# Last pass of an MLP: squares and sums of the next layer's norm issued earlier, and the next layer's first projections reordered

### What does this kernel compute?

```python
for l in range(DEPTH):            # DEPTH = 2, D_MODEL = 1024, 2048 latent + 256 context tokens a core
    h = modulate(rmsnorm(x, norm1_g[l]), sh1, sc1)      # x * rsqrt(mean(x*x)) * g, scaled and shifted
    y = token_mixers(h @ w_in[l], ...)  # A: RG-LRU (conv, gates, GeLU branch), B: GLA (low-rank decay), C: mLSTM (gates)
    x = x + g1 * (y @ w_out[l])
    x = x + g2 * sq_relu_mlp(modulate(rmsnorm(x, norm2_g[l]), sh2, sc2), mlp_w1[l], mlp_w2[l])
return rmsnorm(x, final_g)
```

### Which lines change?

The squares of the last pass of layer 0 are issued by ScalarE in the order in which the second products give the blocks, not in the slots. TensorE sums blocks 0 to 5 behind block 23 of the last quarter and blocks 6 and 7 in the slot, in banks 2 and 3. In layer 1 the low-rank, gate-column and first RG-LRU input projections of chunks 0 to 2 come ahead of those of chunks 3 and 4, with banks 4 to 7 for low-rank results and gate columns. Layer 0's order of projections stays.

```diff
+    def s1_bank(l, p, s):
+        return 2 + s if p == len(PASSES[l]) - 1 else 4 + s
+    def lr_bank(l, c):
+        return 4 + c % 3 if l else c % 4
...
+            ahead = range(3) if l else range(5)
+            for c in ahead:
+                low_rank(c)
             e.wait_ge(*d_w24.at(l))
-            take(3, v_lr, 'pre', l)
-            for t in range(NCH):
-                inst = chain(ps(3 * 512 + t * 24, 24), [(HT[:, k, t * 128:(t + 1) * 128], W24[:, k, :]) for k in range(8)])
-            inst.then_inc(*pe_lr.up('pre', l))
+            take(7 if l else 3, v_lr, 'pre', l)
+            for c in ahead:
+                gate_columns(c)
+            if l:
+                lru_in(0, ahead)
+                for c in (3, 4):
+                    low_rank(c)
+                for c in (3, 4):
+                    gate_columns(c)
...
-            lru_in(0)
+            lru_in(0, (3, 4) if l else range(5))
             lru_gate_branch(0)
...
+            def sums1(p, s, ks):
+                t0, n, _ = passes[p][2][s]
+                e.wait_ge(*a_mlp.at('sq1' if ks[-1] == 7 else 'sq1a', l, p, s))
+                for k in ks:
+                    inst = e.matmul(ps(s1_bank(l, p, s) * 512, n), lhsT=ONESb, rhs=Y[:, k, t0:t0 + n], start=(k == 0), stop=(k == 7))
+                return inst
...
                     if f == 9:
                         for s, (t0, n, _) in enumerate(passes[p][2]):
-                            e.wait_ge(*a_mlp.at('sq1', l, p, s))
+                            if p == len(passes) - 1:
+                                sums1(p, s, range(6, 8)).then_inc(*pe_mlp.up('s1', l, p, s))
+                                continue
...
+                        if f == 23 and q == 3 and l < DEPTH - 1 and p == len(passes) - 1:
+                            for s in range(ns):
+                                take(s1_bank(l, p, s), a_mlp, 'ln1', l, p, s)
+                                sums1(p, s, range(6))
...
-                    if f < 8:
+                    if f < 8 and p < len(passes) - 1:
                         for s in range(ns):
                             squares('1', p, s, [f])
...
+                elif l < DEPTH - 1:
+                    for k in range(8):
+                        for s in range(ns):
+                            squares('1', p, s, [k])
```

More of the change, by code:

```diff
@@ L493, in tensor_program, with low_rank, gate_columns, lru_in @@
             e.wait_ge(*d_wl.at(l))
-            for c, (t0, n, _) in enumerate(CHUNKS):
+            def low_rank(c):
+                t0, n, _ = CHUNKS[c]
                 e.wait_ge(*h_ready(l, c))
-                take(c % 4, v_lr, 'lr', l, c)
-                chain(ps(c % 4 * 512, n, np_=16), proj(Wl, 16, c)).then_inc(*pe_lr.up('lr', l, c))
-            e.wait_ge(*d_w24.at(l))
-            take(3, v_lr, 'pre', l)
-            for t in range(NCH):
-                inst = chain(ps(3 * 512 + t * 24, 24), [(HT[:, k, t * 128:(t + 1) * 128], W24[:, k, :]) for k in range(8)])
-            inst.then_inc(*pe_lr.up('pre', l))
+                b = lr_bank(l, c)
+                take(b, v_lr, 'lr', l, c)
+                chain(ps(b * 512, n, np_=16), proj(Wl, 16, c)).then_inc(*pe_lr.up('lr', l, c))
+            def gate_columns(c):
+                for t in tiles_of(c):
+                    inst = chain(ps((7 if l else 3) * 512 + t * 24, 24), [(HT[:, k, t * 128:(t + 1) * 128], W24[:, k, :]) for k in range(8)])
+                if c == 4:
+                    inst.then_inc(*pe_lr.up('pre', l))
+            def lru_in(a, cs=range(5)):
+                e.wait_ge(*d_wx[a].at(l))
+                for c in cs:
+                    t0, n, _ = CHUNKS[c]
+                    take(c, v_ga, 'cv', l, a, min(c + 1, 4), 3)
+                    chain(XP[:, t0:t0 + n], proj(Wx[a], 128, c)).then_inc(*pe_ga.up('x', l, a, c))
+            ahead = range(3) if l else range(5)
+            for c in ahead:
+                low_rank(c)
+            e.wait_ge(*d_w24.at(l))
+            take(7 if l else 3, v_lr, 'pre', l)
[7 more added lines that the diff above has]
+                    gate_columns(c)
             if l == 0:
                 ada(1)
[L506 to L510, removed]
             turn_ = [0]
@@ L804, in after @@
                         for s, (t0, n, _) in enumerate(passes[p][2]):
-                            e.wait_ge(*a_mlp.at('sq1', l, p, s))
+                            if p == len(passes) - 1:
+                                sums1(p, s, range(6, 8)).then_inc(*pe_mlp.up('s1', l, p, s))
+                                continue
                             take(4 + s, a_mlp, 'ln1', l, p, s)
-                            chain(ps((4 + s) * 512, n), [(ONESb, Y[:, k, t0:t0 + n]) for k in range(8)]).then_inc(*pe_mlp.up('s1', l, p, s))
+                            sums1(p, s, range(8)).then_inc(*pe_mlp.up('s1', l, p, s))
                 elif f % 5 == 2 and f // 5 < passes[p][1] // 128:
@@ L1004, in vector_program @@
                 e.wait_ge(*pe_lr.at('lr', l, c))
-                e.tensor_copy(out=LRT[:, t0:t0 + n], in_=ps(c % 4 * 512, n, np_=16)).then_inc(*v_lr.up('lr', l, c))
+                e.tensor_copy(out=LRT[:, t0:t0 + n], in_=ps(lr_bank(l, c) * 512, n, np_=16)).then_inc(*v_lr.up('lr', l, c))
             o, _ = PC['mgb']
             e.wait_ge(*pe_lr.at('pre', l))
-            tt(PRE, v3(ps(3 * 512, 432), 24), PRM[:, l, o:o + 24].unsqueeze(1).broadcast_to([128, NCH, 24]), ALU.add).then_inc(*v_lr.up('pre', l))
+            tt(PRE, v3(ps((7 if l else 3) * 512, 432), 24), PRM[:, l, o:o + 24].unsqueeze(1).broadcast_to([128, NCH, 24]), ALU.add).then_inc(*v_lr.up('pre', l))
             if l == 0:
@@ L1616, in squares @@
                     inst = act(dst, XT[p % 2][:, k, o:o + n], AF.Square)
+                    if key == '1' and k == 5 and p == len(passes) - 1:
+                        inst.then_inc(*a_mlp.up('sq1a', l, p, s))
                 if k == 7:
@@ L1628, in factors @@
                 rs = RS[:, o:o + n]
-                act(rs, ps((s if key == '2' else 4 + s) * 512, n), AF.Ln, bias=EPSC[:, 0:1], scale=1.0 / D).then_inc(*a_mlp.up('ln' + key, l, p, s))
+                act(rs, ps((s if key == '2' else s1_bank(l, p, s)) * 512, n), AF.Ln, bias=EPSC[:, 0:1], scale=1.0 / D).then_inc(*a_mlp.up('ln' + key, l, p, s))
                 e.wait_ge(*a_mlp.at('ln' + key, l, p, s))
```

### What does the profiler show before the change?

How to read it: one execution, slowest core, us unless ns; L and a number is a source line. 1 busy time by engine, 2 the same in 40 slices (tenths; PEclk the granted TensorE clock), 3 DMA queues, 4 the chain that set the end, 5 groups by cost and what they waited for, 6 DMA issues and landing times.

```text
span 2587.9 us, 42817 instructions; the slowest of 8 cores (2557.8 to 2587.9 us)
## 1 busy us (share of the span) xinstructions
PE 2068.7 (80%) x14718; PEld 1179.0 (46%) x14718; DVE 1147.5 (44%) x1914; ACT 1049.2 (41%) x2034; POOL 382.3 (15%) x443
## 2 busy tenths in 40 slices
PE   4467348988865899999998815898885599999996
PEld 3133125554432556666654302565443266665543
DVE  5252666634552432432421466664455342352342
ACT  1352677743331422422521577774332331341231
POOL 0123411222230000000001242122322000000000
PEclk8689669998967899999999856999996799999998
DMA  9999376553314122432453308664411422233352
GB/s 206 223 124 137 58 74 75 62 57 41 41 17 147 66 99 74 146 139 82 147 119 76 39 1 85 73 70 54 50 18 17 154 98 82 82 135 132 102 187 81
DMA packets 173728, 237.44 MB, mean 92 GB/s; under 512 B 66192, under 2 KB 141008, under 8 KB 161232
## 3 DMA queue, kind: packets, MB, share of 16 engines
q0 software_dynamic: 141968, 87.25, 27.2%
q1 hardware_dynamic: 22192, 120.19, 13.8%
q10 hardware_dynamic: 9360, 27.26, 3.1%
HBM read 285.76 MB, written 60.82 MB: 134 GB/s over the span
## 4 chain that ended last, share of the span: by engine, by line
PE 69%; DVE 9%; ACT 7%; issue 7%; DMA 5%; POOL 2%; DVEq 1%; ACTq 0%; POOLq 0%; SPq 0%
PE psum L436 43%; PE psum L851 18%; DMA AW<-ada_w 2%; DMA XT<-xs 2%; ACT BUF L1328 2%; DVE IM L879 1%; PE psum L672 1%; ACT GRS L1328 1%; PE psum L706 1%; DVE IM L868 1%; DVE GSC L868 1%; DMA ST<-x 1%; DVE GZ L876 1%; PE psum L700 1%; ACT H L1328 1%
## 5 line engine op out<-in xcount | busy, mean ns | idle before, releaser
L436 PE MATMUL psum<-H,RING 128*128 128x384 bf16 (+2 forms) x2816 | 480.7, 333 | 21.8 <-ACT H L1328 21.8
L436 PEld LDWEIGHTS psum<-H,RING 128*128 128x128 bf16 x2816 | 277.0, 98 | 220.9 <-issue 29.2
L851 PE MATMUL psum<-A1Y,RING 128*128 128x384 bf16 (+2 forms) x2112 | 359.3, 331 | 6.2 <-DVE XT L876 6.2
L876 DVE SCALAR_TENSOR_TENSOR XT<-psum,MOD,XT 128x384 f32<-128x384 f32 (+2 forms) x176 | 103.7, 625 | 510.3 <-PE psum L851 403.7
L1328 ACT ACTIVATE TM<-psum 128x384 f32<-128x384 f32 (+2 forms) x352 | 175.7, 500 | 299.4 <-PE psum L436 158.2
L851 PEld LDWEIGHTS psum<-A1Y,RING 128*128 128x128 bf16 x2112 | 206.2, 98 | 156.7 <-issue 11.5
L868 DVE TENSOR_TENSOR A1Y<-TM 128x384 bf16<-128x384 f32 (+2 forms) x264 | 149.5, 570 | 190.9 <-ACT TM L1328 190.3
L868 DVE TENSOR_TENSOR GSC<-psum,CB 128x1024 bf16<-128x1024 f32 x108 | 131.8, 1220 | 205.4 <-PE psum L652 130.3
L1328 ACT ACTIVATE H<-XT 128x384 bf16<-128x384 f32 (+2 forms) x88 | 42.5, 525 | 304.7 <-DVE XT L876 304.7
L436 PE MATMUL psum<-BUF,WO 128*128 128x384 bf16 (+2 forms) x704 | 129.6, 348 | 39.7 <-DVE XT L876 33.3
L851 PE MATMUL psum<-A1X,RING 128*128 128x384 bf16 (+2 forms) x704 | 121.7, 331 | 0.0
(11 more groups left out here) (218 smaller groups left out, 3288.8 us busy)
## 6 DMA issues: line engine op xcount, KB each, us to landing
RING<-w1s SPq DMA_DIRECT2D x48, 1024.0 KB, 4.9
RING<-w2s SPq DMA_DIRECT2D x48, 1024.0 KB, 5.0
AW<-ada_w POOLq DMA_DIRECT2D x24, 1024.0 KB, 16.9
w1s<-mlp_w POOLq DMA_DIRECT2D x16, 1024.0 KB, 51.4
w2s<-mlp_w POOLq DMA_DIRECT2D x16, 1024.0 KB, 15.1
XT<-xs ACTq DMA_DIRECT2D x5, 3072.0 KB, 25.1
xs<-XT ACTq DMA_DIRECT2D x3, 3072.0 KB, 14.1
ST<-x SPq DMA_DIRECT2D x16, 512.0 KB, 6.3
```

The source lines that it names most:

```text
L436: inst = e.matmul(out, lhsT=lhsT, rhs=rhs, start=(i == 0), stop=(i == len(pairs) - 1))
L851: inst = e.matmul(ps(b * 512, n), lhsT=v3(RING[i % NR], 256)[:, f % 16, kt * 128:(kt + 1) * 128], rhs=a1t(l, f, t0 - p0, n), start=(f == 0 ...
L876: return e.scalar_tensor_tensor(out=out, in0=in0, scalar=sc, in1=in1, op0=op0, op1=op1)
```

### What were the times without the change?

| | |
|---|---|
| time, median of 3 runs | 2597.36 us (2596.04 to 2843.26) |
| the profiled execution | 2589.44 us; span of its slowest core 2587.9 us, cores 2557.8 to 2587.9 us |
| busy, share of that span | PE 80%, PEld 46%, DVE 44%, ACT 41%, POOL 15% |
| chain that ended last, by engine | PE 69%, DVE 9%, ACT 7%, issue 7%, DMA 5% |
| mean granted TensorE clock of the core | 0.886 |
| stretch 1430 to 1435 us | PE busy 0.00 of 5.00 us, granted clock 0.50 |
| stretch 1440 to 1445 us | PE busy 5.00 of 5.00 us, granted clock 1.00 |

### What was predicted before the run?

One serial chain between the layers (second products, squares, sums, norm, projections) was taken to set the time. Earlier resumption 4.5, moved work 6.4 and clock about 1 sum to 12 us less: 2585 us, range 2579 to 2593.

### What happened to the run time?

Change in run time: -0.42%.

The change takes 2585.98 us where the kernel before took 2596.70 us in the same series (medians of 6 runs each). The ratio is 0.9958, 95% interval 0.9941 to 0.9975: 10.9 us less, with an interval of 6.5 to 15.3 us. Of the six runs of each kernel two are slow, with the cores of a die at a lower granted clock, and the ratio is taken from the other four.

The account below looks back on a forecast made before the run.

Parts of the forecast that it names:

- one chain: Between the layers: one serial chain sets the time, ending in 40.6 us of projections in which TensorE is never idle.
- the forecast had 6.4: Layer boundary: 80 gate matmuls (2.1 us) and three input-projection chunks (4.3 us) move into idle time, together 6.4 us.
- Forecast 2.0 us ahead of the last product: Under the second products: 12 of 16 sums cost about 2.0 us of TensorE at full clock.
- TensorE resuming 4.5 us earlier: Behind the norm: the spill, landing near 1430.5, holds back VectorE's low-rank copies; the stretch resumes near 1431, 4.5 us earlier.
- 6.3 in place of 4.5 us: Norm: starts 8.3 less 2.0, that is 6.3 us earlier, and ends near 1429; the spill cuts this to 4.5.
- The path was the forecast one: VectorE's low-rank copies, whose bank the fourth chunk's projection needs, wait for the spill.
- The forecast's own way to a loss: Spill shares transfer time with weight loads, lands after 1440, convolution starts no earlier: 2599 us; no separate chance given.
- the forecast landing near 44.4 us: Spill of the last pass: needs 17.0 us and lands near 1430.5, where it landed near 1427.8 before.
- a low-rank pair at full clock: Low-rank pair of 5.53 us: 3.5 us at full clock, up to 2 us gained if it holds; about 1 counted.
- The sum of 12 us: Whole kernel: 4.5 (resumption) + 6.4 (moved work) + about 1 (clock) = 12 us, 0.46%.

Follow-up runs that it names:

- the early norm alone: Squares and sums as in the change, layer 1's projections in the old order and old banks; ratio to the kernel before 0.9979 (0.9964 to 0.9994).

### Why was the prediction right?

It gave 2585 us, and 2585.98 us was measured. The kernel is faster because TensorE waits less at the boundary of the layers: with most squares and sums done under the second products its first idle time fell from 8.28 to 2.05 us, and 6.7 us of projections now fill part of the second. Point by point:

- **What bounds the boundary.** The prediction held that one chain sets it: end of the second products, squares, sums, norm, then a stretch of projections in which TensorE never rests. The trace bears it out. Before, the time from VectorE's updates ahead of the last quarter to the first gate product was 89.5 us (median over the cores); after, 79.3. The 10.2 us fit the 10.9 us (6.5 to 15.3) of the whole kernel; in its later part, from TensorE's resumption to the first gate product, the stretch fell by 6.0 us where the forecast had 6.4.
- **The main cause.** Two gains of about the same size, each measured alone. With the early squares and sums alone the stretch was 7.2 us shorter and the kernel's ratio 0.9979; with the reordered projections alone 6.0 us shorter and the ratio 0.9966. The second is work that fell into an idle time: 80 of 144 gate matmuls (2.17 us) and three of five input chunks (4.49 us) now run while the norm is still under way.
- **The price of the sums.** Forecast 2.0 us ahead of the last product; the last update was done 1.95 us later (26.57 instead of 24.62 us into the stretch). The forecast did not ask whether that price bought anything. It did not while the spill ended the wait: with all sums behind the last product and the rest as in the change the norm ended only 0.5 us later, the spill was issued 1.95 us earlier, and the stretch was 77.3 us, 2.1 less. The gain of this half comes from the early squares.
- **The spill.** The forecast said that the residual's spill would end the wait in place of the norm, and by how much: TensorE resuming 4.5 us earlier. It resumed 4.2 us earlier (medians 49.2 and 45.0 us into the stretch). Without this step its sum would have had 6.3 in place of 4.5 us. The runs put the loss higher: the halves alone add up to 13.2 us, the change gave 10.2. With three quarters of the spill sent under the last products the stretch was 75.8 us on every core, 13.7 less than before. The path was the forecast one as well, the psum bank of the fourth chunk's projection: with that result in a free bank and the spill untouched, TensorE resumed as soon as the norm was done and the stretch was 76.8 us. The forecast's own way to a loss, a spill that the weight loads delay until about 54 us into the stretch, did not come about: the latest copy that waited for it began at 46.4 us.
- **Sizes that were off, and luck.** The spill was put at the 17.0 us it took before on the slowest core. Over all cores it took 14.7 to 17.8 us before and 15.5 to 19.4 after (median about 17.4), which spread the stretch over 3.8 us from core to core. It was issued 26.8 us into the stretch, where the forecast's landing and duration imply 27.4. These two misses cancelled, so that the forecast landing near 44.4 us was met (the copy that waited for it began at 44.5 us, median over the cores) in part by luck. And VectorE's part of the norm ended 1.1 us earlier than forecast, 40.9 us into the stretch where the old 48.3 less 6.3 us gives 42.0; behind the spill this was worth nothing.
- **The clock.** About 1 us was counted for a low-rank pair at full clock. It gave nothing: 5.43 us for the 16 matmuls on core 2 (5.0 to 6.4 over the cores), against 5.53 (5.3 to 5.5) before. The granted clock was 0.50 from 1425 to 1430 us on core 2, the lower level of 1.2 GHz, after an idle time of 7.04 us; the first three chunks, more columns than these two, had taken 4.49 us at 1.00. With the projections reordered and squares and sums as before, only 2.89 us were idle, and the clock had fallen there too, to 0.50 with 5.19 us for the pair. The Trainium skill, in TensorE: Matmul & The Clock Gate, Part 1, says that an idle TensorE is gated down to 1.2 GHz; by that rule the trace agrees, with 1.00 at the end of the work and 0.50 when it resumed.

The sum of 12 us thus held 1 us of clock that never came, 0.3 us too much for the resumption (4.5 for 4.2) and 0.4 us too much for the moved work (6.4 for 6.0). That the time came out within 1 us of 2585 is partly luck, since the measured gain itself is known only to about 4 us either way.

### What carries over to other kernels?

When a long serial stage is shortened, look for transfers that were issued beside it and had been hidden by it: the next wait is often theirs, and it comes with the scatter of the DMA. Follow such a late transfer to the place where it reaches the bounding engine; here that was one choice of psum bank, and three quarters of the transfer sent earlier gave back 3.5 us of the stretch at the boundary, another bank 2.5 us; in the time of the whole kernel neither stands clear of the change. Work that is put under a busy engine is not free: 12 small matmuls under the products put everything behind them 1.95 us later. Move first what another engine does (here ScalarE's squares), and move such matmuls only if they stand on what ends the wait.

### What had not been expected of the hardware

The same spill of 3072 KB, with eight weight loads of 256 KB beside it, took between 14.7 and 19.9 us on different cores and in different kernels. The scatter does not come from the change: with squares, sums and spill as before and only the projections reordered it took 16.7 to 19.0 us, where the kernel before shows 14.7 to 17.8, each in one execution. TensorE's clock was lost in idle times as short as 2.89 us (projections alone reordered) and 2.78 us (all sums behind the last product, where the granted clock was 0.53 from 1426 to 1428 us, the first 2 us of work behind the idle time). In the kernel with the early norm alone, TensorE stopped inside a run of 144 gate-column matmuls for 2.26 us on core 1, 2.75 us on core 5 and 0.96 us on core 3, each time behind the 101st. The kernel before has a shorter stop behind the 102nd, 0.36 us on core 1 and 0.19 us on core 5, so its place belongs to the run of matmuls and not to the early norm. Where the projections are reordered the run is split into 80 and 64, and no such stop shows. The profile names no releaser, and what it was stays open.
